# A third pair of gate and up buffers in a mixture of experts, and identity products on TensorE before it

## The diff under test

The gate and up weights get a third buffer, so that expert n uses buffer n modulo 3; the down weights keep two. The load of expert n into it now waits for the gate and up products of expert n-3 instead of n-2, the down weights of expert 1 are loaded before the expert block, and the gate and up weights of expert 2 at its start with no wait. The loops over experts on SyncE and TensorE are unrolled by six instead of two. Space comes from small tiles that now share storage with others. TensorE multiplies the identity by rows at hand: four 128x512 products before the last tile's transposes, four before its ranks, and 24 products of 128x128 at the start of the expert block. The clearing of the two row buffers moves from the start of the expert block into the routing, the making of `gate_half` moves behind the first expert's elementwise work, and the load of the last norm's gain moves to the start of the last block.

```diff
...
         sp.dma_start(wg[1][:, :, :], gate_v[1]).then_inc(s_gu[1], 16)
-        sp.dma_start(g_fin[:, :], norm_final_g.rearrange("(a d) -> a d", a=1).to_broadcast([P, D])).then_inc(s_g6, 16)
         sp.wait_ge(s_yt, 16)
...
         sp.dma_start(wu[1], up_v[1]).then_inc(s_gu[1], 16)
+        sp.dma_start(by_pairs(wd[1]), down_v[1]).then_inc(s_dn[1], 16)
...
                 code_rows(t - 1)
+        pool.wait_ge(s_wout, NT)
+        for i in range(2):
+            pool.memset(y_t[:, 4 + i, :], 0.0).then_inc(s_clean, 1)
         code_rows(NT - 1)
...
+        def hold_clock(n):
+            for _ in range(n):
+                pe.matmul(bank[:, 2, :], ident[:, :], xn[:, 0, 0:512], start=True, stop=True)
         def turn_rows(t):
+            if t == NT - 1:
+                pe.wait_ge(s_x1_done, NT - 1)
+                hold_clock(4)
             pe.wait_ge(s_xn4, t + 1)
...
         def ranks(t):
+            if t == NT - 1:
+                hold_clock(4)
             pe.wait_ge(s_both, t + 1)
...
-tmp = e_("tmp", [P, NT, NE])
+tmp = y_t[:, 6, NE * 8:NE * 16].rearrange("p (t e) -> p t e", e=NE)
+wg.append(e_("wg2", [P, DC, DF]))
+wu.append(e_("wu2", [P, DC, DF]))
 xe = [y_t[:, 4 + i, :] for i in range(2)]
-xe_mid = e_("xe_mid", [P, DC, EB])
+xe_mid = gate_attn[:, :].rearrange("p (k t) -> p k t", k=DC)
 xe_t = e_("xe_t", [P, DC, EB])
...
 picked = e_("picked", [P, NT, 3])
-cmp8 = e_("cmp8", [P, NE, 8])
+cmp8 = y_t[:, 6, 0:NE * 8].rearrange("p (e s) -> p e s", s=8)
 ovn = e_("ovn", [P, NE])
 ov_end = e_("ov_end", [P, NE])
-ended = e_("ended", [1, NOV_T, NE])
+ended = y_t[0:1, 7, :].rearrange("p (b e) -> p b e", b=NOV_T)
 over_f = e_("over_f", [1, NOV_T + 1])
...
 shift_half = e_("shift_half", [P, DC])
-gate_half = e_("gate_half", [P, DF])
+gate_half = aff[:, :, :].rearrange("p t e -> p (t e)")
...
-def gate_and_up(pe, buf, full):
+def gate_and_up(pe, buf, full, into):
...
             if full:
-                mm = pe.matmul(gate_up[buf][:, i, :], rows_of_chunk(k, full), w[:, k, :], **ends)
+                mm = pe.matmul(gate_up[into][:, i, :], rows_of_chunk(k, full), w[:, k, :], **ends)
                 continue
             for h in range(2):
-                mm = pe.matmul(gate_up[buf][h * HB:(h + 1) * HB, i, 0:DF // 2], rows_of_chunk(k, full),
+                mm = pe.matmul(gate_up[into][h * HB:(h + 1) * HB, i, 0:DF // 2], rows_of_chunk(k, full),
                                w[:, k, h * DF // 2:(h + 1) * DF // 2], **ends)
...
     def _(sp):
-        def load_gate_up(n, b):
-            sp.wait_ge(s_gu_done, n + 1)
+        def load_gate_up(n, b, wait=True):
+            if wait:
+                sp.wait_ge(s_gu_done, n)
             sp.dma_start(wg[b][:, :, :], gate_v[ds(n, 1)].rearrange("a p k f -> p (a k) f")).then_inc(s_gu[b], 16)
...
-        with sp.Fori(0, NE // 2 - 1) as it:
-            for b in (1, 0):
-                load_gate_up(it * 2 + 3 - b, 1 - b)
-                load_down(it * 2 + 2 - b, b)
+        load_gate_up(2, 2, wait=False)
+        with sp.Fori(0, (NE - 4) // 6) as it:
+            for c in range(6):
+                load_gate_up(it * 6 + (3 + c), c % 3)
+                load_down(it * 6 + (2 + c), c % 2)
+        load_gate_up(NE - 1, 0)
+        load_down(NE - 2, 0)
         load_down(NE - 1, 1)
...
-        def first_products(n, b, loads):
+        def first_products(n, b, w, loads):
             def stage(full):
-                pe.wait_ge(s_gu[b], loads)
+                pe.wait_ge(s_gu[w], loads)
                 pe.wait_ge(s_xt_ok, n + 1)
...
                 pe.wait_ge(s_h5, n + 1)
-                gate_and_up(pe, b, full).then_inc(s_gu_done, 1)
+                gate_and_up(pe, w, full, b).then_inc(s_gu_done, 1)
             by_size(pe, n, stage)
...
-        def step(n, b, gu_loads, dn_loads, xe_loads):
-            first_products(n, b, gu_loads)
+        def step(it, c):
+            n = it * 6 + c
+            b, w = c % 2, c % 3
+            first_products(n, b, w, it * 64 + 32 * (c // 3 + 1))
             turn_act(n - 1, 1 - b)
-            if xe_loads is not None:
-                take_rows(n + 1, 1 - b, xe_loads)
-            last_product(n - 1, 1 - b, dn_loads)
+            take_rows(n + 1, 1 - b, it * 48 + 16 * ((c + 1) // 2 + 1))
+            last_product(n - 1, 1 - b, it * 48 + 16 * ((c - 1) // 2 + 1))
+        for _ in range(24):
+            pe.matmul(bank[:, 0, 0:P], ident[:, :], ones[:, :], start=True, stop=True)
         take_rows(0, 0, 16)
-        first_products(0, 0, 32)
+        first_products(0, 0, 0, 32)
         take_rows(1, 1, 16)
-        with pe.Fori(0, NE // 2 - 1) as it:
-            step(it * 2 + 1, 1, it * 32 + 32, it * 16 + 16, it * 16 + 32)
-            step(it * 2 + 2, 0, it * 32 + 64, it * 16 + 16, it * 16 + 32)
-        step(NE - 1, 1, 16 * NE, 8 * NE, None)
+        with pe.Fori(0, (NE - 4) // 6) as it:
+            for c in range(1, 7):
+                step(it, c)
+        last = (NE - 4) // 6
+        for c in range(1, 4):
+            n = 6 * last + c
+            first_products(n, c % 2, c % 3, 64 * last + 32 * (c // 3 + 1))
+            turn_act(n - 1, 1 - c % 2)
+            if n + 1 < NE:
+                take_rows(n + 1, 1 - c % 2, 48 * last + 16 * ((c + 1) // 2 + 1))
+            last_product(n - 1, 1 - c % 2, 48 * last + 16 * ((c - 1) // 2 + 1))
         turn_act(NE - 1, 1)
...
     def _(pool):
-        for i in range(2):
-            pool.memset(xe[i], 0.0).then_inc(s_clean, 1)
         pool.wait_ge(s_clean, 2)
...
         link(dve.tensor_copy(side_by_side(shift_half[:, :]), apart(moe_perm[:, 0, :])))
-        for h in range(2):
-            link(dve.tensor_copy(gate_half[h * HB:(h + 1) * HB, :], gate_moe[h * HB:(h + 1) * HB, h * 512:h * 512 + 512]))
...
         gates()
+        for h in range(2):
+            link(dve.tensor_copy(gate_half[h * HB:(h + 1) * HB, :], gate_moe[h * HB:(h + 1) * HB, h * 512:h * 512 + 512]))
         for n in (1, 2):
...
 sq6 = c_("sq6", [P, D])
+g_fin = c_("g_fin", [P, D])
 rs6 = c_("rs6", [P, 3, NT])
...
     def _(sp):
+        sp.dma_start(g_fin[:, :], norm_final_g.rearrange("(a d) -> a d", a=1).to_broadcast([P, D])).then_inc(s_g6, 16)
         pairs = expert_out.rearrange("(t p j) d -> t p (j d)", p=P, j=2)
...
             dve.wait_ge(s_sd4, NT + t + 1)
+            if t == 0:
+                dve.wait_ge(s_g6, 16)
             link(dve.reciprocal(rs6[:, 2, t:t + 1], rs6[:, 1, t:t + 1]))
...
-        dve.wait_ge(s_g6, 16)
         for t in range(NT):
...
             dve.wait_ge(s_xr[t], 32)
...
```

More of the change, by code:

```diff
@@ L772, in build @@
         over = ctx.enter_context(nc.sbuf_tensor("over", [1, 64], I32))
-        g_fin = ctx.enter_context(nc.sbuf_tensor("g_fin", [P, D], F32))
         ex = ExitStack()
@@ L786, in build @@
         steps = e_("steps", [P, 8])
-        ones_row = e_("ones_row", [P, NE])
         iota_b = e_("iota_b", [P, NOV_T])
@@ L798, in build @@
         by_pairs = lambda w: w.rearrange("p (h c) d -> p h (c d)", h=2)
-        s_gu = [sem(f"s_gu{i}") for i in range(2)]
+        s_gu = [sem(f"s_gu{i}") for i in range(3)]
         s_dn = [sem(f"s_dn{i}") for i in range(2)]
@@ L838, in build @@
         s_pre = sem("s_pre")
-        s_sizes = sem("s_sizes")
         s_xst = [sem(f"s_xst{i}") for i in range(2)]
@@ L845, in build @@
         s_coded = sem("s_coded")
-        N_IOTA = 13
+        s_clean = sem("s_clean")
+        N_IOTA = 12
         s_wo = sem("s_wo")
@@ L895, in _ @@
                 pool.iota(iota_b[:, :], pattern=[[1, NOV_T]], base=0, channel_multiplier=0, **imp).then_inc(s_iota, 1)
-                pool.memset(ones_row[:, :], 1.0).then_inc(s_iota, 1)
                 pool.iota(iota_r[:, :], pattern=[[1, EB]], base=0, channel_multiplier=0, **imp).then_inc(s_iota, 1)
@@ L1133, in _ @@
                 link(dve.tensor_copy(counts[:, :], bank[:, 1, 0:NE]))
-                dve.tensor_copy(sizes[:, :], counts[0:1, :]).then_inc(s_sizes, 1)
+                link(dve.tensor_copy(sizes[:, :], counts[0:1, :]))
                 dve.wait_ge(s_table, NT)
@@ L1184, in build @@
         s_out5 = [sem(f"s_out5{i}") for i in range(2)]
-        s_clean = sem("s_clean")
         s_ix_in = sem("s_ix_in")
@@ L1271, in gated_out @@
             else:
-                dve.tensor_tensor(oe[buf][:, 0:512], bank[:, DOWN, :], gate_half[:, :], ALU.mult).then_inc(s_done, 1)
+                dve.tensor_tensor(oe[buf][:, 0:512], bank[:, DOWN, :], gate_half, ALU.mult).then_inc(s_done, 1)
         def idle(pool, at):
@@ L1492, in gates @@
                     link(dve.reduce_sum(ovn[:, :], cmp8[:, :, :], AX_X))
-                    link(dve.tensor_tensor_scan(ov_end[:, :], ones_row[:, :], ovn[:, :], 0.0, ALU.mult, ALU.add))
+                    link(dve.tensor_tensor_scan(ov_end[:, :], ones[:, 0:NE], ovn[:, :], 0.0, ALU.mult, ALU.add))
                     link(dve.tensor_tensor(ov_base[:, :], ov_end[:, :], ovn[:, :], ALU.subtract))
@@ L1536, in build @@
         s_v_ix = sem("s_v_ix")
```

(7 more changed lines are left out.)

## The computation

```python
h = rms_norm(x, norm_moe_g[l]) * (1 + sc_m) + sh_m
x = x + g_m * moe_ffn(h, router_w, router_b, exp_w_gate[l], exp_w_up[l], exp_w_down[l])
return rms_norm(x, norm_final_g)

# moe_ffn: sigmoid router, best group of 8 experts, top 2 in it; rows sorted by expert
def expert_rows(args):
    xb, e = args                       # w_gate, w_up: 64 x 1024 x 512; w_down: 64 x 512 x 1024
    return (jax.nn.silu(xb @ w_gate[e]) * (xb @ w_up[e])) @ w_down[e]
```

## The kernel as it stood

| what | value |
|---|---|
| time, median of 3 (us) | 2103.92 |
| profiled execution: its time / its span (us) | 2097.84 / 2096.1 |
| TensorE busy | 1814.9 us (87%) |
| VectorE busy | 865.2 us (41%) |
| ScalarE busy | 405.2 us (19%) |
| GpSimd busy | 320.7 us (15%) |
| moved by DMA | 538.96 MB, 257 GB/s mean |
| granted TensorE clock, mean | 0.946 |

### Its profile

The page is one execution under the profiler, slowest core; times in us unless marked ns, Lnnn a source line. Parts: engine busy times, 40 slices in busy tenths (PEclk is TensorE's granted clock), DMA queues, the critical chain, the costliest instruction groups (busy, mean ns, idle before and its releaser), DMA issues. The chain is left out here.

```text
span 2096.1 us, 36937 instructions
## 1 busy us (share of the span) xinstructions
PE 1814.9 (87%) x12269; PEld 1149.8 (55%) x12270; DVE 865.2 (41%) x2206; ACT 405.2 (19%) x1006; POOL 320.7 (15%) x730
## 2 busy tenths in 40 slices
PE   4899999979999997898587887997799787989970
PEld 4455548967766776454354544454455454544540
DVE  2311122157766677366353233333234323433336
ACT  1200000047665665233000000000000000000002
POOL 0200000022311101001112211211211211111210
PEclk8999999989999999999699999999999999999995
DMA  7845430032652234602199999999999999999985
GB/s 241 312 154 159 147 97 12 1 80 68 138 123 62 62 78 119 242 32 97 39 424 423 424 422 422 407 413 423 424 400 401 426 424 420 403 406 364 419 337 242
DMA packets 107397, 538.96 MB, mean 257 GB/s; under 512 B 20596, under 2 KB 49388, under 8 KB 73508
## 3 DMA queue, kind: packets, MB, share of 16 engines
q1 hardware_dynamic: 87704, 489.90, 61.2%
q0 software_dynamic: 19600, 47.83, 6.2%
HBM read 516.87 MB, written 42.28 MB: 267 GB/s over the span
## 5 line engine op out<-in xcount | busy, mean ns | idle before, releaser
L1244 DVE TENSOR_TENSOR xe_mid<-bank,gain_half 128x512 f32<-128x512 f32 x55 | 38.1, 692 | 483.9 <-PE bank L1197 482.9
L1233 PE MATMUL bank<-wd_all,act_t 128*64 128x512 f32 x880 | 202.6, 601 | 36.6 <-ACT act_t L1266 35.1
L1213 PE MATMUL bank<-y,xe_t 128*64 128x256 f32 x1600 | 189.6, 397 | 36.3 <-DMA y<-in_exp_w_up 35.7
L1250 ACT ACTIVATE act_h<-bank 128x256 f32<-128x256 f32 (+1 forms) x64 | 26.5, 414 | 956.3 <-PE bank L1213 754.5
L412 PE MATMUL bank<-y,win 128*128 128x512 f32 x480 | 209.2, 593 | 1.9 <-ACT y L469 1.9
L1213 PEld LDWEIGHTS bank<-y,xe_t 128*64 128x64 f32 x1600 | 137.5, 143 | 98.0 <-issue 56.0
L1213 PE MATMUL bank<-wg,xe_t 128*64 128x256 f32 x960 | 133.3, 439 | 51.7 <-DMA y_t<-in_exp_w_up 50.1
L1276 POOL TENSOR_TENSOR pool_idle<-ones 128x1 f32<-128x1 f32 x254 | 48.3, 190 | 764.2 <-DVE y_t L1272 631.3
L2040 ACT ACTIVATE x<-x,low 128x128 f32<-128x128 f32 (+3 forms) x224 | 148.7, 664 | 43.4 <-DVE low L2102 41.6
L412 PEld LDWEIGHTS bank<-y,win 128*128 128x128 f32 x480 | 90.7, 191 | 109.1 <-issue 106.4
L1213 PEld LDWEIGHTS bank<-wg,xe_t 128*64 128x64 f32 x960 | 90.5, 159 | 104.5 <-issue 77.7
(11 more groups left out here) (309 smaller groups left out, 2371.4 us busy)
## 6 DMA issues: line engine op xcount, KB each, us to landing
wd_all<-in_exp_w_down SPq DMA_DIRECT2D x64, 2048.0 KB, 21.5
wg<-in_exp_w_gate SPq DMA_DIRECT2D x32, 2048.0 KB, 14.7
y<-in_exp_w_gate SPq DMA_DIRECT2D x32, 2048.0 KB
y<-in_exp_w_up SPq DMA_DIRECT2D x32, 2048.0 KB
y_t<-in_exp_w_up SPq DMA_DIRECT2D x32, 2048.0 KB, 21.4
x<-in_ada_w SPq DMA_DIRECT2D x24, 1024.0 KB, 5.9
qk_rows<-x POOLq DMA_DIRECT2D x28, 512.0 KB, 3.6
x<-in_x SPq DMA_DIRECT2D x16, 512.0 KB, 9.4
```

The lines of the kernel that those rows point to most:

```text
L1213: mm = pe.matmul(gate_up[buf][h * HB:(h + 1) * HB, i, 0:DF // 2], rows_of_chunk(k, full), w[:, k, h * DF // 2:(h + 1) * DF // 2], **ends)
L1233: mm = pe.matmul(bank[half * HB:(half + 1) * HB, DOWN, :], flat[:, at:at + HB], w, **ends)
```

## Timing with the edit

The edit cost 0.84% of the run time.

The change makes the kernel slower: 2116.49 us (median of 14 runs, 2109.21 to 2127.55) against 2096.25 us for the kernel before, run beside it (median of 14, 2090.52 to 2107.97). The ratio is 1.0084, with a 95% interval of 1.0061 to 1.0107. The profiled execution took 2114.66 us, with a span of 2113.0 us. Two later executions, of 3624 and 3613 us, one of an experiment's kernel and one of the kernel before, were disturbed and are left out.

The account below looks back on a forecast made before the run. Weight loading was taken to bound the expert stretch (DMA busy 0.99), with TensorE close behind. Terms 15 + 12 + 2 + 2 - 1 = 30 us gave 2074 us, range 2060 to 2088.

Parts of the forecast that it names:

- 15 us from loads made ahead: Before the expert loop: 6.3 MB of expert 1 and 2 weights loaded early, at 423 GB/s, saves 15 us.
- 12 from smaller gaps in the loads of the loop: Expert loop: 24 us of DMA time lost where the next buffer isn't free; the third buffer recovers 12 us.
- 2 from an earlier end of the first expert: First expert's gate and up products: no clearing (1.86 us), faster clock (about 3 us), against a slower gather; 2 us net.
- 2 from the routing: Routing: a faster TensorE clock gains about 2 us.
- less 1 in the last block: Last block: waiting for its gain loses 1 us.
- instruction gaps of a longer loop: TensorE's six-step loop: 0.6 us at each of 64 experts adds 38 us, about 2112 us; chance of slower 0.02.
- the gather's contention: First expert's gather beside 4 MB of weights: 8.7 us under load, against 4.5 from issue to transposes before.
- The 3 us from a full clock: First expert's products, 16.75 us on a clock partly at half speed, save about 3 us once it is up.

## Afterwards

### Why the prediction was wrong

The forecast was 2074 us, 30 us faster, with a chance of 0.94 for faster; the kernel became 0.84% slower, 2116.5 against 2096.3 us. The sum was: 15 us from loads made ahead, 12 from smaller gaps in the loads of the loop, 2 from an earlier end of the first expert, 2 from the routing, less 1 in the last block.

**The main cause is TensorE's loop over experts, unrolled by six.** The prediction named instruction gaps of a longer loop as the way in which it could be slower, and gave all slower outcomes together 0.02. That was the step that failed: the sum put the cost of the longer loop at nothing. At the first expert of a pass TensorE stops for about 4.2 us and again for 2.3 us with nothing to wait for but its instructions: 52.8 us in the loop, in 16 stops, not 0.6 us at each of 64 experts as that sentence had it. Its total of 2112 us lies near the measured time by luck: it starts from a gain of 30 us that did not come, and adds a cost of another kind and size. From 1100 to 2000 us the instruction queue fetches 93 blocks of 16 KB, and none in the kernel before, whose two-step body stays where it is. With TensorE's steps written out and everything else of the change kept, the stops vanish and the ratio to the kernel before goes from 1.0084 to 0.9955, about 27 us; in the two profiles the experts, from the end of the first expert's products to the last down product, take 990.8 us instead of 1008.1. Writing out TensorE's steps in the kernel before brings 71 fetches and no cost (0.9993), so straight code is fetched in time and only a jump back to dropped code is paid for. The Trainium skill, "Runtime: NRT & Kernel Launch", section "Instruction fetch mechanics", says that fetching ahead is sequential, in 16 KiB blocks, and that a taken branch to code outside what is held stalls the engine; block size, stall and the harmless straight code agree with these runs.

**Why the stops cost more here than in the kernel before.** Put alone into the two-buffer kernel, the loop unrolled by six costs 0.28%, 6 us. It stops once in each pass there (29.2 us of "issue"), and waits for weights shrink in exchange. In the changed kernel waits for weights shrink too, to 39 us from 95 written out, about as much as the stops take. But there are two stops in a pass, and the products between and behind them run with the clock down (1.2 GHz for 10.2 us from 1138.7 us on): at expert 7 the gate products take 6.8 us instead of 3.6. A stop harms where DMA runs dry: TensorE falls behind, a full expert with 14 us of gate and up products comes next, and the queue stands. Windows of the kernel after at three such places (busy by engine, clock, DMA share, GB/s):

```profile
1353.40:1358.00 4.60, 4.60 (x25) 2.17 (x25) 1.41 (x2) 0.00 (x0) 0.27 (x2) 1.00 0.39 137
1831.40:1839.00 7.60, 7.60 (x32) 3.62 (x32) 4.12 (x5) 0.00 (x0) 0.32 (x3) 1.00 0.34 120
1934.90:1947.00 12.10, 11.38 (x49) 5.66 (x49) 7.76 (x7) 1.18 (x2) 0.50 (x3) 1.00 0.12 33
```

TensorE is busy there nearly from end to end and the loads wait for it. Written out, the stretches of the same length around the same loads have DMA shares of 1.02, 0.98 and 0.53. Over the experts up to the last landing, the share that DMA leaves unused adds up to 34 us with the loop and 21 written out. That these 13 us and the slower clock make up the price of the loop is worked out from two profiles, not tested by itself.

**The head start of 15 us: half of it did not arrive.** The 6.3 MB were moved ahead as forecast. But after the first expert's products the one queue loads expert 3's gate and up weights and then stops at the down weights of expert 2, whose buffer is free only after a later product; DMA moves 30 GB/s for 7 us. I had seen that the down weights keep two buffers, and not counted it here. With TensorE's steps written out, putting each pair of gate and up loads one place further ahead in the queue closes that gap, but buys only 3.4 us at the end of the experts and nothing that the times can tell (0.9961 against 0.9955); TensorE then waits for down weights instead, 112.4 us.

**The 12 us from gaps inside the loop: not there.** I had taken 24 us of gaps and expected the third buffer to cover half. With the stops gone, DMA's unused share between the first products and the last landing adds up to 14 us beside that first gap, and to 16 us in the written-out kernel with two buffers, so the third buffer is worth some 2 us of it. The queue waits for down buffers for 874 us and for a gate and up buffer once, so the third buffer can't be filled ahead.

**The 2 us from an earlier first expert: a loss of 4.8 us.** I had named the gather's contention, and taken too little for it: its rows took 11.2 us instead of 4.5, where I had taken 8.7, because 4.2 MB of weights are issued 2 us ahead of it. With that load held until the rows are in, they take 4.4 us and the first products end 6.7 us sooner. The 3 us from a full clock did not come either: the 24 identity products, taken for 14 us, last 8.4 and end 4.5 us before the rows arrive, and the products take 16.67 us as before (16.75). Where, with the load held, they do meet the transposes, those take half the time and the products 15.67 us, but the identity products then hold TensorE for 2.1 us after the rows are in.

**Small terms.** The routing gained 1.2 us (28.9 instead of 30.1 us from the last residual to the last index), forecast 2. The stretch behind the experts lost 2.2 us, forecast 1: from the issue of the last block's first load to its first row pass 7.6 us instead of 5.0, with the norm's gain in front.

**What stays open.** Of the 16.9 us between the two profiles, 6.5 arise in the attention part, which is unchanged: TensorE's clock is halved there for 13.7 us near 650 us, against 3.4 us near 682 in the profile before. It was halved near 650 us too in the looped kernel whose gate and up loads were put further ahead in the queue (20.5 us), but also, for 13.7 us, in the written-out kernel that holds the third expert's gate and up load until the first rows are in, 2087.8 us and so among the fastest, which has no such loop. Whether it comes more often beside a long loop can't be told from one profile each. It may hold part of the 27 us, of which the experts themselves show 17. Nor do these runs show why the loop with two buffers fetches 42 blocks and that with three 93.

### What to carry to other kernels

Before unrolling an engine's loop, look whether its body still stays in the engine's instruction store: rows of the instruction queue inside the loop, and waits put down to "issue" at the first products of each pass, are the sign. Where buffers ask for a long period, straight code can be cheaper than a long loop. A deeper buffer of one tensor gains little while a queue in strict order stops at another tensor that has no deeper buffer, and a large load put just ahead of a small one that starts the chain delays it, here by 6.8 of the large one's 10 us.

### What the runs showed of the hardware

- A loop body of TensorE ran for over 25 passes, from 1100 to 2000 us, with no instruction fetch at all; one three times as long was fetched again in part or in full at each pass, 42 and 93 blocks of 16 KB in 900 us, with a stop of 4.2 us after the jump and in one case 2.3 us more. Straight code for the same work fetched 70 and 71 blocks, with no "issue" wait over 2 us at its products. As an estimate from that, some 57 experts in the 900 us, an expert takes about 1.2 blocks, the two-expert body 2.5 and the six-expert body 7.5. The Trainium skill, "Runtime: NRT & Kernel Launch", section "Instruction fetch mechanics", gives TensorE 128 KiB for its instructions, and says beside it that the store is only two lines of 16 KiB, fetched ahead purely in sequence. A loop of about 2.5 blocks that is never fetched again agrees with the first statement and not with the second, and the measurement decides.
- A gather issued 2 us after 4.2 MB of weight loads landed in 11.2 us, one without them in 4.4 us: the difference, 6.8 us, is most of the 10 us that the weights take at 423 GB/s (an estimate from their size).
- Behind 8.4 us of identity products and 4.5 us of idle time the first transposes took 1.97 us; with no idle time between them, 1.04 us.
